# A third of the weight blocks multiplied in plain float32, prefix tokens loaded earlier, conv taps moved off VectorE

## What was changed

97 of the 300 blocks are no longer split. `SPLIT_BLOCKS` gives how many of a unit's four blocks are: none in units 0 to 3, all in units 4 to 11, and then 2 or 3. The first blocks of a unit are the plain ones: PE multiplies the raw block by float32 tokens (`xs_f`, `br_f`, `hid_f`) in one plain float32 product, after waiting for the load alone. ACT and DVE split only the blocks that remain. The ring of high parts has 4 places in place of 5.

The prefix tokens are loaded behind unit 0 in place of behind unit 3. The gains are multiplied on DVE in fewer and wider instructions, the sums of squares are three additions in place of one reduction, and the steps of the prefix's norm stand earlier in the plans. Two of the four groups of Conformer channels run their taps on POOL in place of one, with two product buffers in turn. In the feed-forward the copies into the line and the first tap go to ACT.

```diff
@@ -84,7 +84,7 @@
 for _i, (_name, _k) in enumerate(BLOCKS):
     FIRST.setdefault(_name, _i // UB)
     END[_name] = _i // UB
-RAW, HI = 7, 5
+RAW, HI = 7, 4
 MORE_RAW, MORE_FROM = 2, 26
 RAW_TURN = [RAW + i for i in range(MORE_RAW)] + [(MORE_FROM + i) % RAW for i in range(RAW)]
 RAW_SLOT = [u % RAW if u < MORE_FROM else RAW_TURN[(u - MORE_FROM) % (RAW + MORE_RAW)] for u in range(UNITS)]
@@ -92,15 +92,14 @@
 RAW_LAST = [max([v for v in range(u) if RAW_SLOT[v] == RAW_SLOT[u]], default=None) for u in range(UNITS)]
 HELD = [END[n] for n in ("bc", "xs0", "xs1", "v")]
 XTILES = ("bc", "xs0", "xs1")
-DVE_BLOCKS = 2
 
 
 CONV_ORDER = (8, 9, 10, 11, 0, 1, 2, 3, 4, 5, 6, 7)
 PRE_ORDER = (8, 9, 0, 1, 2, 3, 4, 5, 6, 7)
 CONV_LINE = (0, 1, 2, 3, 4, 5, 6, 7, 0, 1, 2, 3)
-CONF_DVE, CONF_POOL = (0, 1, 2), (3,)
-TAPS_DVE = {6: 9, 8: 12, 10: 9, 14: 3, 16: 6, 19: 6, 20: 3 * CKW}
-TAPS_POOL = {6: 4, 7: 8, 8: 4, 9: 8, 10: CKW}
+CONF_DVE, CONF_POOL = (0, 1), (2, 3)
+TAPS_DVE = {6: 6, 8: 8, 10: 6, 14: 2, 16: 4, 19: 4, 20: 2 * CKW}
+TAPS_POOL = {6: 6, 7: 10, 8: 4, 9: 10, 10: 10, 16: 2 * CKW}
 
 PARAM_BLOCKS = [("norm1_g", KD), ("conf_w", 4 * CKW), ("conf_b", 4), ("conf_ln_g", 4), ("conf_ln_b", 4),
                 ("ssm_w", 12 * SKW), ("ssm_b", 12), ("ssm_g", KD), ("norm2_g", KD), ("ffn_w", NF * FKW), ("ffn_b", NF)]
@@ -131,6 +130,21 @@
 PLAIN = [u for u in range(UNITS) if u not in ENDING and u + 1 not in HELD]
 
 
+SPLIT_BLOCKS = [0] * 4 + [4] * 8 + [2] * 6 + [3] * 12 + [2] * 12 + [3] * 33
+assert len(SPLIT_BLOCKS) == UNITS
+SPLIT_UNITS = [u for u in range(UNITS) if SPLIT_BLOCKS[u]]
+
+
+def parts(u):
+
+    s = SPLIT_BLOCKS[u]
+    return {0: [], 1: [(3, 4)], 2: [(2, 4)], 3: [(1, 3), (3, 4)], 4: [(0, 2), (2, 4)]}[s]
+
+
+HI_COUNT = [sum(1 for v in SPLIT_UNITS if v <= u) for u in range(UNITS)]
+HI_SLOT = [(HI_COUNT[u] - 1) % HI for u in range(UNITS)]
+HI_LAST = [SPLIT_UNITS[HI_COUNT[u] - 1 - HI] if SPLIT_BLOCKS[u] and HI_COUNT[u] > HI else None for u in range(UNITS)]
+LO_BEFORE = [sum(len(parts(v)) for v in range(u)) for u in range(UNITS)]
 STARTING = {-2: -1, -1: 0, 0: 1, 1: 3, 2: 3, 3: 5, 4: 7}
 
 
@@ -297,14 +313,14 @@
             else:
                 e.wait_ge(w_used, PLAIN.index(u) + 1)
 
-        first_part, second_part = slice(0, DVE_BLOCKS * BANK), slice(DVE_BLOCKS * BANK, UB * BANK)
-
         def split_lo(e, u):
 
-            e.wait_ge(w_hi, u + 1)
-            for part in (first_part, second_part):
-                e.tensor_tensor(w_part(u, 1)[:, part], raw(u)[:, part],
-                                w_part(u, 0)[:, part].bitcast(F32), ALU.subtract).then_inc(w_lo_done, 1)
+            if parts(u):
+                e.wait_ge(w_hi, HI_COUNT[u])
+            for j0, j1 in parts(u):
+                cols = slice(j0 * BANK, j1 * BANK)
+                e.tensor_tensor(w_part(u, 1)[:, cols], raw(u)[:, cols],
+                                w_part(u, 0)[:, cols].bitcast(F32), ALU.subtract).then_inc(w_lo_done, 1)
 
         def slots(e, split, work_at):
 
@@ -357,11 +373,11 @@
             load(work[:, :, PRE:PRE + P], ins["x_main"], "x_main_landed")
             unit(0)
             load(consts[:, :], ins["consts"], "consts_landed")
+            load(w_dt[:, :, :], ins["w_dt"], "w_dt_landed")
+            load(work[:, :, 0:PRE], ins["x_pre"], "x_pre_landed")
             unit(1)
             unit(2)
             unit(3)
-            load(w_dt[:, :, :], ins["w_dt"], "w_dt_landed")
-            load(work[:, :, 0:PRE], ins["x_pre"], "x_pre_landed")
             for u in range(4, RAW):
                 unit(u)
             load(rows[:, :], ins["rows"].partition_broadcast(P), "rows_landed")
@@ -486,10 +506,13 @@
         @block.scalar
         def _(act):
             def split_hi(u):
-                if u >= HI:
-                    wait_used(act, u - HI)
+                if not SPLIT_BLOCKS[u]:
+                    return
+                if HI_LAST[u] is not None:
+                    wait_used(act, HI_LAST[u])
                 act.wait_ge(w_landed[RAW_SLOT[u]], 16 * (RAW_USE[u] + 1))
-                act.activation(w_part(u, 0), raw(u), ACT.Copy).then_inc(w_hi, 1)
+                cols = slice(parts(u)[0][0] * BANK, UB * BANK)
+                act.activation(w_part(u, 0)[:, cols], raw(u)[:, cols], ACT.Copy).then_inc(w_hi, 1)
 
             def move(dst, src, done):
                 act.dma_start(dst, src).then_inc(sem(done), 16)
@@ -763,6 +791,21 @@
                     act.wait_ge(sem("stored_v"), 16)
                 freed(act.activation(tok[0:R, t % 4], tile_acc(name), ACT.Copy, scale=stat(RMS2, R)), name)
 
+            def lines_f(t):
+                act.wait_ge(sem("f_turned"), t + 1)
+                if t == 0:
+                    act.wait_ge(sem("line_f_start"), 2)
+                src = by_block(tr[t % 2], R)
+                ln = line_f[:, UPB * t:UPB * (t + 1)]
+                act.activation(ln[:, :, FKW - 1:FKW - 1 + NP_], src[:, 0:UPB, 0:NP_], ACT.Copy).then_inc(sem("line_f"), 1)
+                act.activation(ln[:, :, LINE_F - TS:], src[:, 0:UPB, NP_:R], ACT.Copy).then_inc(sem("line_f"), 1)
+                act.wait_ge(sem("line_f"), 2 * (t + 1))
+                if t >= 2:
+                    act.wait_ge(sem("f_hid"), t - 1)
+                for r in range(UPB):
+                    act.activation(cv_f[:, t % 2, r], ln[:, r, 0:n_f], ACT.Copy,
+                                   scale=param("ffn_w", (UPB * t + r) * FKW)).then_inc(sem("f_first"), 1)
+
             def silu_f(t):
                 act.wait_ge(sem("f_conv"), UPB * (t + 1))
                 for r in range(UPB):
@@ -792,8 +836,8 @@
                 act.activation(stat(UNUSED + 1), eps[:, 0:1], ACT.Copy)
 
             plan = {
-                -2: [copy_table, x_main], -1: [squares_main], 1: [root_main, sigmoid_a], 2: [squares_prefix],
-                3: [lambda: x_prefix(0), root_prefix, lambda: x_prefix(1)], 5: [lines_a, raw_x(0)], 6: [dt_exp, store_a, store_line_a, lambda: store_x(0)],
+                -2: [copy_table, x_main], -1: [squares_main, root_main, squares_prefix],
+                1: [lambda: x_prefix(0), root_prefix, lambda: x_prefix(1), sigmoid_a], 5: [lines_a, raw_x(0)], 6: [dt_exp, store_a, store_line_a, lambda: store_x(0)],
                 7: [lines_x(0), raw_x(1), convs(0, 4)], 8: [decays, lambda: store_x(1)], 9: [lines_x(1), raw_x(2), convs(4, 8)],
                 10: [b_rows, lambda: store_x(2)], 11: [lines_x(2), lambda: conv_start(8), lambda: conv_start(9)],
                 12: [gelu_v, load_b_gate],
@@ -821,6 +866,24 @@
 
         @block.tensor
         def _(pe):
+            def plain_stationary(name, k):
+
+                if name in ("a2", "a1", "bc", "xs0", "xs1", "v"):
+                    return xs_f[:, k]
+                if name[0:4] == "gmlp":
+                    return br_f[:, k]
+                if name[0:4] == "conf":
+                    return br_f[:, 4 + k]
+                if name[0:3] == "ssm":
...
@@ -839,43 +902,51 @@
                     return hid[:, part, k]
                 return xs_main[:, k, part, 0:R]
 
-            def ready(name, k):
-
-                if name == "a2":
-                    pe.wait_ge(sem("x_lo"), k + 1)
-                elif (name, k) == ("gmlp0", 0):
-                    pe.wait_ge(sem("gm_lo"), 1)
-                elif (name, k) == ("conf0", 0):
-                    pe.wait_ge(sem("c_lo"), 1)
-                elif name == "ssm0" and k % 4 == 0:
-                    pe.wait_ge(sem("y_lo"), k // 4 + 1)
-                elif name == "wo0" and k % 4 == 0:
-                    pe.wait_ge(sem("mx_lo"), k // 4 + 1)
-                elif name == "up0" and k % 4 == 0:
-                    pe.wait_ge(sem("x2_lo"), k // 4 + 1)
-                elif name == "down0" and k % UPB == 0:
-                    pe.wait_ge(sem("f_lo"), k // UPB + 1)
+            waited = {}
+
+            def ready(name, k, split):
+
+                kind = name.rstrip("0123456789")
+                half = k // 4 + 1
+                plain, parted = {
+                    "gmlp": (("gm_f", 1), ("gm_lo", 1)), "conf": (("c_silu", 4), ("c_lo", 1)),
+                    "ssm": (("y_scaled", half), ("y_lo", half)), "wo": (("mx_f", half), ("mx_lo", half)),
+                    "up": (("x2_scaled", half), ("x2_lo", half)),
+                    "down": (("f_hid", k // UPB + 1), ("f_lo", k // UPB + 1)),
+                }.get(kind, (("x_gain", half), ("x_lo", 1)))
+                of, value = parted if split else plain
+                if waited.get(of, 0) < value:
+                    waited[of] = value
+                    pe.wait_ge(sem(of), value)
 
             PASSES = ((0, 0), (0, 1), (1, 0))
 
             def unit(u):
-                pe.wait_ge(w_hi, u + 1)
+                first_split = UB - SPLIT_BLOCKS[u]
+                if first_split:
+                    pe.wait_ge(w_landed[RAW_SLOT[u]], 16 * (RAW_USE[u] + 1))
                 for j, (name, k) in enumerate(BLOCKS[u * UB:(u + 1) * UB]):
```

(123 more changed lines are left out.)

43 lines of the change are left out of this document (17 added, 26 removed).

## The computation

```python
def rmsnorm(x, g):
    xf = x.astype(jnp.float32)
    y = xf * lax.rsqrt(jnp.mean(xf * xf, axis=-1, keepdims=True) + EPS)
    return (y * g.astype(jnp.float32)).astype(x.dtype)
...
def layer(x, hist_a, h_ssm, hist_ssm, hist_ffn, lp):
    ...
    h = rmsnorm(x, norm1_g)
    proj = h @ w_in
    ...
    a1, a2, z, xbc, dt_raw, u, v = jnp.split(proj, [o1, o2, o3, o4, o5, o6], axis=-1)
    ga = a1 * jax.nn.sigmoid(a2)
    ca, new_hist_a = causal_dwconv(hist_a, ga, conf_conv_w, conf_conv_b)
    y_a = jax.nn.silu(layernorm(ca, conf_ln_g, conf_ln_b)) @ conf_w_out
    xbc_c, new_hist_ssm = causal_dwconv(hist_ssm, xbc, ssm_conv_w, ssm_conv_b)
    xbc_c = jax.nn.silu(xbc_c)
    ...
    y_b = rmsnorm(y_ssd * jax.nn.silu(z), ssm_norm_g) @ ssm_w_out
    u = jax.nn.gelu(u)
    vn = layernorm(jax.nn.gelu(v), gmlp_ln_g, gmlp_ln_b)
    y_c = (u * chunk_spatial(vn, gmlp_w_s, gmlp_b_s)) @ gmlp_w_out
    gates = jax.nn.sigmoid(h @ w_gate + b_gate).reshape(n, t, N_BRANCH, D_MODEL)
    mixed = gates[:, :, 0] * y_a + gates[:, :, 1] * y_b + gates[:, :, 2] * y_c
    x = x + mixed @ w_o
    h2 = rmsnorm(x, norm2_g)
    up = h2 @ ffn_w_up
    ag, av = up[..., :D_FF], up[..., D_FF:]
    agc, new_hist_ffn = causal_dwconv(hist_ffn, ag, ffn_conv_w, ffn_conv_b)
    x = x + (jax.nn.silu(agc) * av) @ ffn_w_down
    return x, new_hist_a, new_h, new_hist_ssm, new_hist_ffn, vn
```

## Baseline

| | before |
|---|---|
| time, median of 3 | 382.2 us (381.97 to 384.73) |
| profiled execution | 382.67 us |
| its span, slowest core | 380.8 us (cores 377.3 to 380.8) |
| PE busy | 321.7 us, 84% |
| DVE busy | 334.7 us, 88% |
| ACT busy | 230.1 us, 60% |
| POOL busy | 66.2 us, 17% |
| moved by DMA | 86.12 MB, mean 226 GB/s |
| mean granted PE clock, by core | 0.949 to 0.963 |
| chain that ended last | DVE 55%, PE 24%, issue 8%, ACT 6%, DMA 5% |

### Profiler output for the unedited kernel

One profiled execution on the slowest core, in us unless ns is written; L12 is line 12 of the kernel. 1 busy time (PEld: TensorE's weight loads), 2 busy tenths in 40 slices (PEclk: granted clock), 3 DMA queues, 4 the chain that ended last, 5 costly groups with the idle time before them and its releaser, 6 DMA issues.

```text
span 380.8 us, 4336 instructions; the slowest of 8 cores (377.3 to 380.8 us)
## 1 busy us (share of the span) xinstructions
PE 321.7 (84%) x1475; PEld 217.9 (57%) x1475; DVE 334.7 (88%) x570; ACT 230.1 (60%) x265; POOL 66.2 (17%) x90
## 2 busy tenths in 40 slices
PE   0598779989999993988989899599879998999892
PEld 0473678988998651555645455255545554555461
DVE  2767994998898999999999989996999999999963
ACT  4679725526437796565496439354667868676911
POOL 0000178816870006200001500000000000000010
PEclk9999869998999997899999989789989999999997
DMA  7998932405005499539997667879969999898001
GB/s 197 322 323 283 344 124 93 147 0 220 3 0 225 152 306 345 200 111 307 312 365 287 219 233 273 292 250 314 326 223 303 302 327 351 298 313 317 5 2 30
DMA packets 15717, 86.12 MB, mean 226 GB/s; under 512 B 2524, under 2 KB 4916, under 8 KB 6025
## 3 DMA queue, kind: packets, MB, share of 16 engines
q1 hardware_dynamic: 14200, 82.56, 64.5%
q10 hardware_dynamic: 1495, 3.28, 2.7%
HBM read 84.22 MB, written 1.61 MB: 225 GB/s over the span
## 4 chain that ended last, share of the span: by engine, by line
DVE 55%; PE 24%; issue 8%; ACT 6%; DMA 5%; SPq 1%; DVEq 0%; ACTq 0%
DVE w_lo L306 25%; PE ps L876 12%; PE ps L902 10%; DMA w_raw<-in_weights 5%; DVE more_lo L306 4%; ACT w_hi_part L492 4%; DVE cscr L1276 3%; DVE work L1506 3%; DVE ca L1284 2%; DVE work L1504 1%; DVE xs_pre L1185 1%; DVE tok L1333 1%; DVE cscr L1172 1%; ACT xc L555 1%; DVE rstd_b L1176 1%
## 5 line engine op out<-in xcount | busy, mean ns | idle before, releaser
L306 DVE TENSOR_TENSOR w_lo<-w_raw,w_hi_part 128x1024 fp32r<-128x1024 f32 x126 | 150.8, 1245 | 9.8 <-ACT w_hi_part L492 9.7
L492 ACT ACTIVATE w_hi_part<-w_raw 128x2048 fp32r<-128x2048 f32 x63 | 119.0, 1905 | 19.6 <-DMA w_raw<-in_weights 9.2
L876 PE MATMUL ps<-w_hi_part,xs_main 128*70 128x512 f32 (+1 forms) x240 | 81.7, 423 | 14.4 <-DVE w_lo L306 14.4
L876 PE MATMUL ps<-w_hi_part,br 128*70 128x512 f32 x272 | 89.9, 413 | 1.4 <-issue 1.1
L876 PEld LDWEIGHTS ps<-w_hi_part,xs_main 128*70 128x70 f32 (+1 forms) x240 | 39.7, 170 | 32.3 <-issue 16.0
L876 PEld LDWEIGHTS ps<-w_hi_part,br 128*70 128x70 f32 x272 | 38.2, 146 | 26.8 <-issue 6.7
L902 PE MATMUL ps<-xs_pre,w_hi_part 128*128 128x390 f32 x160 | 43.9, 357 | 5.5 <-DVE xs_pre L1185 4.1
L876 PE MATMUL ps<-w_lo,xs_main 128*70 128x512 f32 (+1 forms) x112 | 45.8, 409 | 0.0
L876 PE MATMUL ps<-w_lo,br 128*70 128x512 f32 x104 | 43.0, 414 | 0.0
L902 PEld LDWEIGHTS ps<-xs_pre,w_hi_part 128*128 128x128 f32 x160 | 31.0, 200 | 6.4 <-issue 4.4
L306 DVE TENSOR_TENSOR more_lo<-more_raw,w_hi_part 128x1024 fp32r<-128x1024 f32 x24 | 28.2, 1217 | 2.2 <-ACT w_hi_part L492 2.2
(11 more groups left out here) (225 smaller groups left out, 423.6 us busy)
## 6 DMA issues: line engine op xcount, KB each, us to landing
w_raw<-in_weights SPq DMA_DIRECT2D x63, 1024.0 KB, 7.5
more_raw<-in_weights SPq DMA_DIRECT2D x12, 1024.0 KB, 7.0
work<-in_x_pre SPq DMA_DIRECT2D x1, 1560.0 KB, 21.2
gates<-in_b_gate ACTq DMA_DIRECT2D x1, 840.0 KB
rows<-in_rows SPq DMA_DIRECT2D x1, 536.0 KB, 20.2
work<-in_x_main SPq DMA_DIRECT2D x1, 512.0 KB, 5.8
b_tok<-in_state_ssm ACTq DMA_DIRECT2D x1, 512.0 KB, 10.6
out_ssm_p<-h_pre ACTq DMA_DIRECT2D x1, 512.0 KB, 2.8
```

What stands on the lines that cost most here:

```text
L306: e.tensor_tensor(w_part(u, 1)[:, part], raw(u)[:, part], w_part(u, 0)[:, part].bitcast(F32), ALU.subtract).then_inc(w_lo_done, 1)
L492: act.activation(w_part(u, 0), raw(u), ACT.Copy).then_inc(w_hi, 1)
L876: mm = pe.matmul(acc[a][0:lhs.shape[-1]], lhs, w_part(u, wp)[:, j * BANK:(j + 1) * BANK], start=(k == 0 and n == 0), stop=(k == KBLOCKS[na ...
```

## A guess before measuring

PE was to be the bound: 344 us of work, about 8 until first units land, 7 idle at the end and a few of waits made 364 us; gains counted from the old time gave 358. Forecast 361 us, range 352 to 371.

## On the chip

The kernel now needs 2.8% less time.

The changed kernel takes 372.5 us (median of 5, 371.5 to 374.7) against 382.2 us: ratio 0.972, 95% interval 0.965 to 0.979. The medians stand for 2.5% less time, where 5.5% was forecast, and 372.5 us lies 1.5 us above the range.

A forecast was written before the change was run, and what follows sets the result against it.

The forecast's parts named there:

- DVE stops being the bound: Whole kernel: DVE falls to about 255 us and no longer sets the pace; PE becomes the bound.
- The term for the taps and lines moved off DVE: DVE's work: one Conformer channel group less, with taps and lines moved to ACT, frees some 20 us more.
- The price of a plain block: PE's weight products: 0.95 us per plain block against 0.72 split, 0.23 us more each, 22 us for 97.
- PE's work of 344 us: PE over the whole span: 321.7 us busy before plus 22 us for plain blocks, about 344 us.
- The products for the prefix 15 us earlier: Start: prefix tokens land some 10 us earlier, so held products begin near 35 us, not 49.75; 15 us gained.
- the tail: Whole kernel: the unlikely slower outcome, 386 us; slower by over 1% had chance 0.03.
- strongest way to the other side: Dearer plain blocks or a falling clock bring PE's work to 370 us, GpSimd's taps delay the Conformer turn: 386 us.
- a few us of waits left in the middle chains: PE in the middle chains: a few us of remaining waits, one term of the 364 us sum.

## Review

### Why the prediction was too low

The main cause of the measured outcome: 97 plain blocks took splitting off DVE and made PE the bound, which is worth 31 us (403.9 us with all blocks split again, 372.5 with the change). Two new losses took 19.6 us of what there was to win: with the Conformer taps shared as before and the prefix loaded behind unit 3 again, the kernel took 352.9 us.

- **DVE stops being the bound: right.** It was forecast to fall from 335 to about 255 us and fell to 266. The chain went from DVE 55% to PE 83%. The term for the taps and lines moved off DVE was too large: 20 us were expected, and with the taps shared as before DVE was busy only 5 us longer.
- **The price of a plain block: too high.** 0.95 us was taken from four isolated products. In a long run it was 0.86 us against 0.69 for a split block, so PE's added work is 97 x 0.17 = 17 us, not 22.
- **PE's work of 344 us: 22 us too high.** PE's busy time of 344.8 us on the slowest core meets the forecast 344 only by accident: it is that of a core at low clock. A core with full clock was busy 322.0 us, no more than the 321.7 before. The prediction said that some of the 321.7 was PE running slowly behind DVE, and yet the 344 us are the new work added to all of it.
- **The products for the prefix 15 us earlier: wrong, 4.4 us.** These, the held products, began at 45.4 us for 49.8. The prefix landed earlier, and its small dt product began at 18.6 us in place of 28.2, but PE then had four plain units to do (to about 37 us), and DVE made the low parts of the next unit only after the prefix's work (to 41 us). Loaded late again, the prefix cost 0.8 us.
- **The failed step: the granted clock was put into the tail.** The prediction named a falling clock in its strongest way to the other side, gave a slower kernel a chance of 0.03, and had no term for it in the sum. In every one of six executions of the changed kernel at least one pair of neighbouring cores had a mean clock of about 0.91 or less, and the time is the slowest core's. In the execution with a trace three pairs ran at 0.81 from 29 to 34 us on, and the clock was full again by 194 us; there a core at 0.976 ended at 360.2 us and one at 0.906 at 370.7. With the prefix loaded behind unit 3 again, and nothing else put back, all cores kept 0.963 or more in three of four executions and the kernel took 368.1 us.
- **The second failed step: GpSimd's taps were put into the tail as well.** Beside "a few us of waits left in the middle chains" the sum had no wait for them. On a core with full clock PE had nothing left to do at 161.9 us but the turn of the Conformer rows, a transpose that needs the taps of all four channel groups. It stood at 180.6 us before, and GpSimd had its last taps at 175.9: in time for the old place, and a wait of 14.1 us for the new one. With the taps alone shared as before such cores ended at 345.4 to 347.1 us and the kernel took 365.3.
- **How near the forecast came is luck.** The two cores with full clock ended at 360.2 and 361.3 us, beside a forecast of 361 for the kernel. They have the tap wait of 14 us in them, which the sum left out, and 22 us less of PE's work than the sum put in. Without both losses the kernel takes 352.9 us, 8 us less than forecast.
- **Why the old profile hid it.** Cores with a lowered clock existed before. In one execution of the kernel before, two cores had 0.894 and 0.904 and ended at 381.4 and 381.3 us, beside 378.9 to 380.0 us for the others: PE had slack behind DVE, and a mean clock lower by 0.05 cost 2 us. In another two cores had 0.82 and ended at 386.0 and 388.8 us, which the slack no longer covered. With PE as the bound, a mean clock lower by 0.07 costs 9 us.

Each loss hides part of the other: the core at 0.81 reaches the turn at 179.8 us and then waits only 5.4 us. So undoing either alone brings 4.4 or 7.2 us, and both bring 19.6.

The Trainium skill's page "TensorE: Matmul & The Clock Gate", section "Seeing it yourself", states a peak-current limit that takes TensorE to 13/16 of its clock once three cores of a die run dense matmuls. The level agrees with the trace: 13/16 is 0.8125 and the rows show 0.81. It says the limit takes the whole die and lasts while the load does. The measurements decide here, and they differ on both: the low cores came in pairs, in one execution cores 4 and 5 alone (0.906, 0.902) with their die's other pair at 0.97, and with the taps shared as before the clock came back at about 192 us on a core whose PE was busy throughout.

What brings the low clock stays open, and so does why one pair is lowered and another is not: cores 0 and 4 ran the same matmuls at the same times up to 30 us. That it is a limit on current was not tested. It does not need plain float32 weight blocks: with all blocks split a pair was low in four of five executions. It does not need a start without a pause of PE either: in one of these PE stood still up to 40.7 us, and the clock fell to 0.81 at 49. The counts speak for a link with the start all the same, though not for a mechanism. Without a pause at the start a pair was low in ten of ten executions. With one it was low in nine of twenty-three: three of thirteen in the three kernels that keep the early plain blocks, six of ten in the two that split them.

### What to carry to other kernels

When a change moves the bound from DVE to PE, price PE's granted clock anew: look at every core's clock, not the slowest core's alone, because what slack absorbed before is now time. Ask of each helper moved to a slow engine when its result is needed after the gain, not before it: here the turn came due 19 us earlier. And when an engine stops waiting for another, do not take its old busy time for its work: 344 us were forecast for PE and 322 measured. An earlier start is not worth having for itself: 6.4 us of waiting put in at 31 us left the median 2.5 us lower, though not the mean.

### What the runs showed of the hardware

- In the changed kernel TensorE's granted clock stood at 0.81 on pairs of neighbouring cores for about 160 us, beside another pair at 1.00 with the same program. This is neither of the levels of 1.2 and 2.4 GHz (0.50 and 1.00). After a wait of 14.1 us PE showed a mean of 0.57 from 175 to 180 us, and then 1.00.
- The three pairs fell one after the other, at 29, 31 and 34 us, and all six cores were at 1.00 by 194 us. On a core with the taps shared as before the clock came back at about 192 us with PE busy throughout.
- With all blocks split one pair fell at 49 us and another at 274, each within 8 us of having come back to 1.00 after a pause; the second stayed at 0.81 for over 100 us, up to its last matmul.
- A plain float32 product with 512 columns and 70 rows took 0.86 us in a long run, two records, against 0.23 us for a float32r pass; 0.95 us when isolated.
- GpSimd's tap product of 128x100 took 0.54 us at 168 us, while DVE idled, and 2.0 us at 152 us, while DVE split weights. The Trainium skill's page "GPSIMD Engine Reference", section "1. Specifications", says that its SBUF interfaces are shared with VectorE, with contention from instructions that read two SBUF inputs. The trace agrees: from 151.9 to 154.4 us DVE ran instructions with two SBUF inputs, an addition and the splitting subtractions, and at 168 us it was idle.
